# Softmax probabilities normalised by the product that transposes them, in a hybrid attention / Fourier / recurrence backbone

**Profiler page.** The page is one execution under the profiler, slowest core; times in us unless marked ns, Lnnn a source line. Parts: engine busy times, 40 slices in busy tenths (PEclk is TensorE's granted clock), DMA queues, the critical chain, the costliest instruction groups (busy, mean ns, idle before and its releaser), DMA issues.

```text
span 1844.5 us, 24302 instructions
## 1 busy us (share of the span) xinstructions
PE 1723.1 (93%) x9174; PEld 1184.7 (64%) x9174; DVE 859.8 (47%) x1394; ACT 653.8 (35%) x1019; POOL 0.5 (0%) x5
## 2 busy tenths in 40 slices
PE   6999997999999999999889989999899989998986
PEld 2777664898888888988658426665258735873323
DVE  6443878654323333645775405553059504950001
ACT  4222547353212222533364105542048404840001
POOL 0000000000000000000000000000000000000000
PEclk9999999999999999999999899999999999999997
DMA  9563900033223322234632596656999799979995
GB/s 366 172 230 93 374 36 12 13 100 113 67 86 126 101 65 86 92 115 152 258 126 81 223 409 268 231 205 255 409 409 397 265 410 409 399 281 410 409 410 197
DMA packets 118834, 408.62 MB, mean 222 GB/s; under 512 B 13632, under 2 KB 21568, under 8 KB 118720
## 3 DMA queue, kind: packets, MB, share of 16 engines
q1 hardware_dynamic: 118720, 407.07, 58.7%
HBM read 405.98 MB, written 1.05 MB: 221 GB/s over the span
## 4 chain that ended last, share of the span: by engine, by line
PE 73%; DMA 14%; DVE 7%; ACT 4%; issue 2%; SPq 1%; DVEq 0%; ACTq 0%
DMA ring<-in_moe 12%; PE bank L1074 7%; PE bank L1073 7%; PE bank L1075 7%; PE bank L1541 6%; PE bank L1692 3%; PE bank L1694 3%; PE bank L1693 3%; PE bank L1014 3%; PE bank L1015 3%; PE bank L1016 3%; PE bank L1582 2%; DVE region L2431 2%; PE bank L1594 2%; PE bank L1050 1%
## 5 line engine op out<-in xcount | busy, mean ns | idle before, releaser
L2787 DVE TENSOR_TENSOR w_lo<-ring,w_hi 128x1024 fp32r<-128x1024 f32 x198 | 235.0, 1223 | 70.3 <-ACT w_hi L2069 69.0
L1541 PE MATMUL bank<-ring,region 128*64 128x512 f32 x480 | 219.7, 599 | 27.3 <-DMA ring<-in_moe 25.3
L2069 ACT ACTIVATE w_hi<-ring 128x1024 fp32r<-128x1024 f32 x198 | 204.3, 1057 | 96.0 <-PE bank L1594 62.1
L1545 PE MATMUL bank<-ring,region 128*64 128x512 f32 (+1 forms) x480 | 193.9, 535 | 0.0
L1541 PEld LDWEIGHTS bank<-ring,region 128*64 128x64 f32 x480 | 60.4, 137 | 156.9 <-issue 154.0
L1791 ACT ACTIVATE f_hi<-ring 128x1024 fp32r<-128x1024 f32 x76 | 70.1, 944 | 243.5 <-PE bank L1075 243.5
L1073 PE MATMUL bank<-h_hi,ring_lo 128*128 128x512 f32 (+1 forms) x384 | 144.0, 375 | 1.5 <-DVE ring_lo L2224 1.5
L1074 PE MATMUL bank<-h_hi,f_hi 128*128 128x512 f32 (+1 forms) x384 | 144.4, 376 | 0.0
L1075 PE MATMUL bank<-h_lo,f_hi 128*128 128x512 f32 (+1 forms) x384 | 143.6, 374 | 0.0
L1560 PE MATMUL bank<-ring,region 128*64 128x512 f32 x220 | 114.6, 613 | 17.8 <-DMA ring<-in_moe 16.1
L2224 DVE TENSOR_TENSOR ring_lo<-ring,f_hi 128x1024 fp32r<-128x1024 f32 x76 | 81.1, 1083 | 92.6 <-ACT f_hi L1791 92.6
(11 more groups left out here) (429 smaller groups left out, 3410.8 us busy)
## 6 DMA issues: line engine op xcount, KB each, us to landing
ring<-in_moe SPq DMA_DIRECT2D x534, 512.0 KB, 9.2
ring<-in_ada SPq DMA_DIRECT2D x96, 512.0 KB, 7.3
ring<-in_ffn SPq DMA_DIRECT2D x60, 512.0 KB, 3.5
ring<-in_win SPq DMA_DIRECT2D x50, 512.0 KB, 4.4
ring<-in_wo SPq DMA_DIRECT2D x16, 512.0 KB, 9.6
x<-in_x SPq DMA_DIRECT2D x4, 1024.0 KB, 11.5
ring<-in_ffn SPq DMA_DIRECT2D x16, 192.0 KB, 2.4
out_x<-h SPq DMA_DIRECT2D x4, 256.0 KB, 2.6
```

What stands on the lines that cost most here:

```text
L1541: m = pe.matmul(bank[0:HALF, :], xe[:, k, :], s_left[:, c0:c0 + 512], start=(k == 0), stop=(k == KD - 1), tile_position=(0, 0))
L1545: m = pe.matmul(bank[HALF:P, 0:w], xe[:, k, :], s_right[:, c1:c1 + w], start=(k == 0), stop=(k == KD - 1), tile_position=(0, HALF))
L2069: act.activation(w_hi[:, n % PARTS, :], slab, ACT.Copy).then_inc(hi_made, 1)
L2787: dve.tensor_tensor(w_lo[:, n % PARTS, :], ring[:, raw % SLOTS, :], plain(w_hi[:, n % PARTS, :]), ALU.subtract).then_inc(lo_made, 1)
```

**Old kernel.**

- time, median of 3 runs: 1853.77 us (1845.63 to 1854.52)
- profiled execution, own time: 1846.35 us
- its span: 1844.5 us
- TensorE busy: 1723.1 us (93% of the span)
- VectorE busy: 859.8 us (47%)
- ScalarE busy: 653.8 us (35%)
- chain that ended last: TensorE 73%, DMA 14%, VectorE 7%, ScalarE 4%, issue 2%
- queue of the loads: 58.7% of the 16 DMA engines
- window 284 to 313 us (context units, layer 0): TensorE busy 22.72 of 29.00 us, VectorE 24.80, ScalarE 23.11
- window 313 to 345 us (latent units, layer 0): TensorE busy 29.27 of 32.00 us, VectorE 25.93, ScalarE 22.34
- window 954 to 985 us (latent units, layer 1): TensorE busy 26.59 of 31.00 us, VectorE 24.94, ScalarE 23.67

**Task.**

```python
D_MODEL = 1024; SEQ = 256; CTX_LEN = 256; DEPTH = 2
MLA_HEADS = 8; MLA_NOPE = 64; MLA_ROPE = 32; MLA_V = 64
MLA_SCALE = (MLA_NOPE + MLA_ROPE) ** -0.5
Q_BLOCK = 128

def one_block(blk):                      # inside block_attention, for each block of 128 queries
    qn_b, qr_b = blk
    s = jnp.einsum('bqhd,bkhd->bhqk', qn_b, kn) + jnp.einsum('bqhr,bkr->bhqk', qr_b, kr)
    p = jax.nn.softmax(s.astype(F32) * MLA_SCALE, axis=-1)
    return jnp.einsum('bhqk,bkhd->bqhd', p.astype(v.dtype), v)

# latent queries read context and latent keys, context queries read context keys;
# layer 1 has latent queries only
att_l = block_attention(qn_l, qr_l, concat([kn_c, kn_l]), concat([krr_c, krr_l]), concat([v_c, v_l]))
att_c = block_attention(qn_c, qr_c, kn_c, krr_c, v_c)
```

**Patch.** The probabilities are no longer multiplied by the reciprocal sums. VectorE writes, for each block of 128 queries, the identity multiplied by the reciprocal sums of its rows: a 128x128 diagonal matrix, in `scale_diag`, which lies in `msq`, a tile of 128x512 that the attention loop did not use. The transpose against the identity becomes an ordinary matmul whose stationary operand is the block of unscaled probabilities and whose moving operand is that diagonal matrix, so that transposing and scaling are one product. The semaphore `prob_ready`, which TensorE awaits, is now raised by the writing of the diagonal matrix.

```diff
--- before.py
+++ after.py
@@ -631,6 +631,7 @@
         _, kall, qall, vtok, pt, prob = carve([
             [2, T], [HEADS, T], [HEADS, T], [NBLK, HEADS * DV], [2, 4 * SEG], [4, T]])
         f1 = prob
+        scale_diag = msq[:, :].rearrange("p (a b) -> p a b", a=4)
 
         (ht, sel, sg, hs, gates, lg, mx8, ix8, ixf, gt, one_hot,
          rank, cnt, at_pass, gate_pass, xsel, slot_gate, key, top, ids, pick, picked_out,
@@ -1343,8 +1344,9 @@
                             for kk in range(2):
                                 for qb in range(2):
                                     k0 = (2 * k2 + kk) * P
-                                    m = pe.transpose(bank[:, kk * SEG + qb * P:kk * SEG + (qb + 1) * P],
-                                                     prob[:, 2 * (u % 2) + qb, k0:k0 + P], ident[:, :])
+                                    m = pe.matmul(bank[:, kk * SEG + qb * P:kk * SEG + (qb + 1) * P],
+                                                  prob[:, 2 * (u % 2) + qb, k0:k0 + P],
+                                                  scale_diag[:, 2 * (u % 2) + qb, :], start=True, stop=True)
                             close(m)
                 def head_products(todo):
 
@@ -2525,9 +2527,8 @@
                             emptied(dve, ("s", L, i, qb))
                             o.sig(dve.reciprocal(smax[:, 3, c:c + 1], smax[:, 2, c:c + 1]))
                             o.settle()
-                            nk = P * len(key_blocks(units[i][1]))
-                            v = prob[:, 2 * (i % 2) + qb, 0:nk]
-                            o.sig(dve.tensor_scalar(v, v, smax[:, 3, c:c + 1], None, ALU.mult), prob_ready)
+                            o.sig(dve.tensor_scalar(scale_diag[:, 2 * (i % 2) + qb, :], ident[:, :],
+                                                    smax[:, 3, c:c + 1], None, ALU.mult), prob_ready)
                     if L and i == 0:
                         turned_modulation(5)
                         o.settle()
```

**Estimate beforehand.** TensorE was taken as nearly the limit where the change acts. Layer 0 latent units +5.5 us, layer 1 +3 us and context units +0.5 us were put together at +9 us: 1862 us, range 1853 to 1870 us.

**Outcome.** Run time went up by 0.58%.

The changed kernel takes 1860.88 us (median of 13 runs, 1855.01 to 1865.64) against 1851.09 us for the kernel before beside it (13 runs, 1845.63 to 1854.52): a ratio of 1.0058, 95% interval 1.0046 to 1.0070, which is 8.5 to 13.0 us; by the medians it is 9.8 us. The profiled execution of the changed kernel took 1865.09 us and that of the kernel before 1846.35 us. The two traces thus lie at opposite ends of the runs, 18.8 us apart, and only their parts can be compared, not their spans.

A forecast was written before the change was run, and what follows sets the result against it.

The forecast's parts named there:

- The price of a turn: Transposing one 128x128 probability block on TensorE: 0.25 us as a float32 product against 0.139 us, about 0.11 us more.
- Layer 0, latent pairs: Layer 0 attention: 1.8 us more TensorE work a pair against about 0.4 us idle, +1.4 us x 4 = +5.5 us.
- Layer 1: Layer 1 attention: 1.25 us idle and shorter scalings take up more of the work, +0.8 us x 4 = +3 us.
- Context units: Attention's context units: 2.22 us of TensorE idle time hides nearly all the added work, +0.5 us.
- VectorE's saving: Scaling on VectorE: 0.487 us becomes 0.282 us, 0.2 us less in 32 operations; at most 8 us, mostly beside the path.
- The way to a time of 1851 us: Attention: idle time hides layer 1 and context products, scaling's 0.2 us lies on the path, only layer 0 pays; no chance given.

**Why the prediction was right, and the steps that did not hold.**

It forecast +9 us on 1853 us and 1862 us with a range of 1853 to 1870 us; 1860.88 us was measured, 9.8 us over the kernel before, ratio 1.0058 (1.0046 to 1.0070). It gave 0.5 to a change within 0.5% and 0.46 to a larger loss; the loss lies just beyond that border.

**Main cause.** Transposing a 128x128 block in float32 with an ordinary product costs TensorE nearly twice what a transpose costs, 40.4 us for 160 blocks instead of 22.3 us. A pair of latent units transposes 16 such blocks, and from start to start these groups took 1.89 + 1.78 us for 0.93 + 0.87 us before, 1.87 us more. The pair's other work on TensorE stayed, so its whole work rose from 7.21 to 9.08 us, and the idle time there was to hide it in was 0.39 us of a period of 7.60 us in layer 0 and 1.42 us of 8.63 us in layer 1. With nothing changed but the transposes turned into ordinary products against the identity, the kernel took 8.9 us more (6.3 to 11.5), with the same periods as in the full change.

**The price of a turn: right.** The prediction read it from another product of the kernel before, a diagonal matrix with the ones, 0.25 us a piece against 0.139 us for a transpose, so +0.11 us for each block transposed (a turn). The changed kernel shows +0.113 us. The cost goes with the columns: two score products of 512 columns take 1.72 us in the chain of work that ended last, 0.86 us each, and eight turns of 128 columns take 1.78 to 1.98 us, 0.22 to 0.25 us each, about a quarter of it. The granted clock was 1.00 there in the changed kernel too (windows 313 to 345 us and 957 to 995.5 us); at that level, 2.4 GHz, 0.86 us is four cycles for each column. The Trainium skill ("FP8 and Floating Point Precision", section TensorE Precision Notes) gives four passes through the array for true float32; this agrees. The Trainium skill ("TensorE: Matmul & The Clock Gate", section Terms) calls the transpose mode four times faster for float32; here it was twice as fast, 0.11 us for 0.22 us a block back to back, and the measured factor decides. Each of a product's two records came with a weight load of its own.

**Layer 0, latent pairs: right.** Said was 1.8 us more TensorE against 0.4 us of idle time, +1.4 us a pair and 5.5 us in all. The period of a pair went from 7.60 to 9.08 us, +1.48. From the last values product of the context units to the last of the latent units the stretch grew by 5.1 us: 0.7 at the border between the two kinds, twice 1.48 for the full pairs, 1.4 for the last values product, which followed the one before it after 5.08 us and now does after 6.50 us. So three of the four pairs gained what was said and the one at the border half of it. After the change every piece of the chain of a full pair is TensorE's.

**Layer 1: right in size, in part by luck.** Said was +0.8 us a pair, +3 us, for 1.8 us of work that met 1.25 us of idle time and a shorter scaling. These terms leave 0.55 us a pair or less, so the 0.8 doesn't follow from them. The full pairs went from 8.53 and 8.63 us to 9.08 and 9.09 us, +0.5, as the terms would have it; but the stretch up to the first values product, where the loop fills, gained 0.8 us, and the last values product, which followed the one before it after 5.08 us and now does after 6.49, gained 1.4. It makes 3.2 us: what was put too high for the full pairs made up for the two ends, which the prediction did not treat apart. The change in layer 1 alone took 4.6 us (3.0 to 6.5).

**Context units: right.** Said was +0.5 us in all, since 2.22 us of idle time were there. Measured was +0.5 us; the periods even fell from 6.10 to 6.03 us, and the loss came at the border to the latent units.

**VectorE's saving: no help where it was counted on.** The prediction put it at no more than 8 us, mostly beside the path, but let it help layer 1 to take up the added work. The operation did fall from 0.487 to 0.287 us, as read. But with the scaling left at 0.486 us and the product changed, the latent pairs took the same 9.08 us: once TensorE fills the period, VectorE's saving is worth nothing there. By itself, with the transposes kept and the probabilities left unscaled, it gave 2.0 us (interval 0 to 4.1); in its trace each layer's attention is 0.6 us shorter, in layer 1 with full pairs at 8.22 us for 8.63, in layer 0 with full pairs still at 7.60 us. In the full pairs of layer 1 the saving was there only as long as the transposes were. The way to a time of 1851 us that the prediction named needed both the 8 us on the path and a layer 1 that pays nothing; neither was so.

**What stays open.** In the two traces the attention's parts add up to 8.8 us more, and the measured interval is 8.5 to 13.0 us. Whether another 1 or 2 us come from somewhere else isn't settled. With the product alone changed, and so the same TensorE work, it was 8.9 us; the time lost to a lower granted clock behind the attention, told of below, differs from one execution to the next by more than that.

**What to carry to other kernels.**

Folding a scaling into a transpose moves work from VectorE to TensorE: in float32 the ordinary product costs twice the transpose, 0.11 us more for each 128x128 block, and there is one for each block of keys, while the scaling of a whole row of blocks on VectorE was one operation of 0.49 us. Count the idle time of the engine that receives the work in one period of the loop, stage by stage: 0.4 us of idle time against 1.87 us of work gives +1.48 us. Count the ends of the loop apart: where it fills and where it drains, less of the added work is hidden, here 0.8 and 1.4 us of the 3.2 us of layer 1. What the other engine saves counts only if the loop still waits for it afterwards.

**What the runs showed that was not expected.**

The full pairs of latent units in both layers, with periods of 7.60 and 8.63 us before, fall on the same 9.08 us once TensorE is the only thing on the chain.

The granted clock of TensorE behind the attention differs between executions, in stretches where TensorE is busy for over 90% of the time. Two windows of the changed kernel (window, length, busy time and instructions of TensorE, weight loads, VectorE, ScalarE, GpSimd, granted clock, DMA share, GB/s):

```profile
1130.00:1150.00 20.00, 20.00 (x107) 13.32 (x105) 15.70 (x19) 12.66 (x14) 0.00 (x0) 0.92 0.53 194
...
1230.00:1250.00 20.00, 18.31 (x102) 13.75 (x103) 6.04 (x8) 6.28 (x9) 0.00 (x0) 0.77 0.29 98
```

and two windows of the same stage in the kernel before:

```profile
1140.00:1160.00 20.00, 19.58 (x111) 11.76 (x109) 12.32 (x13) 10.36 (x14) 0.00 (x0) 1.00 0.63 238
...
1220.00:1240.00 20.00, 18.34 (x121) 11.93 (x114) 9.19 (x10) 8.90 (x13) 0.00 (x0) 1.00 0.52 184
```

A mean of 0.77 over 20 us is a part of the window at the lower of its two levels, 1.2 GHz, though TensorE was busy for 18.3 us of it. Looked at by single microseconds, the granted clock of the changed kernel falls to 0.50 near 1228.9 us, after TensorE had waited 2.1 us for VectorE, and is back at 1.00 near 1236 us. The kernel before waits as long at the same place (2.10 us, to 1215.9 us) and keeps 1.00. An earlier fall of the changed kernel, near 1129.9 us, came with TensorE busy in every microsecond since 1122. So the pause alone doesn't decide it.

The time follows the granted clock. The same 521 or so matmuls of the experts' stage, from the first to the last product of one line, took 92.5 us at a mean granted clock of 1.00 (kernel before, and change in layer 0 alone), 94.0 us at 0.98 (product alone, and scaling alone), 95.7 us at 0.96 (change in layer 1 alone) and 97.2 us at 0.95 (full change). Over the 13 runs of the changed kernel it is the same: the three fastest, 1855.01 to 1856.66 us, have a mean of 0.991, the six slowest, 1862.0 to 1865.64 us, 0.983 to 0.986.

From the start of the experts' stage to the end, the execution of the changed kernel took 8.0 us longer than that of the kernel before, that with the product alone 1.9 us, with the scaling alone 3.1 us, with the change in layer 0 alone 1.0 us and in layer 1 alone 5.9 us, on the same instructions. This doesn't follow the shift that the attention hands on (10.7, 8.4, -1.9, 3.4 and 1.4 us against the kernel before at the stage's start), and with the 8.8 us of the attention the 8.0 us make up most of the 18.8 us between two single traces whose kernels are 9.8 us apart in the median. What makes the clock fall in one execution and not in another stays open, and so does whether the change has a part in it: the 13 runs of the changed kernel have means of 0.983 to 0.991, 21 runs of the kernel before have 0.986 to 0.989, and with the product alone changed 5 runs have 0.989 to 0.991.
